# Two more places for weight loads, each made of two unused halves, in a decoder block on eight cores

## The diff under test

A tenth and an eleventh extra slot are added, for `wo` 0 and `wo` 1 only, each made of two places of 128 x 1024 and loaded by two transfers. Slot 9 is the last fourth of `x_parts` and the tile `hidden`; slot 10 is half of the place of the own tokens' parts (which extra slot 7 holds earlier) and a part of `work`. To free the fourth of `x_parts`, halves of x of which three blocks of four are used are stored without the gap between them, and TensorE's slices follow. Extra slots 2, 4 and 7 enter one unit later than before, and three small tiles of the group B norm move. SyncE waits for what held the new places before; ScalarE waits once more before it writes the own parts, and VectorE before it writes over the first new place.

```diff
--- before.py
+++ after.py
@@ -64,7 +64,7 @@
 TILE_BANK = (7, 6, 7, 6, 6, 6, 6)
 
 B_BACK_COL = (0, 256, 0, 128)
-RAW_RING, EXTRA = 9, 9
+RAW_RING, EXTRA = 9, 11
 SPLIT_RING, WV_RING, LATE_RING = 4, 3, 6
 LEAD_GIVEN_UP = 3
 Y_RING = 3
@@ -192,7 +192,9 @@
             own = w_parts[:, SPLIT_RING, :, :].rearrange("p t c -> p (t c)")\
                 .rearrange("p (k t q) -> p k t q", k=NK, t=2)
         raw_places = sb("raw_in_place_of_parts_or_own", [P, SPLIT_RING + 1, 2048])
-        x_parts = sb("x_parts", [P, 2, 2, 1024], F32R)
+        with nc.sbuf_tensor("x_parts", [P, 2, 2, 1024], F32R) as x_parts:
+            x_flat = x_parts[:, :, :, :].rearrange("p r t c -> p (r t c)")
+        x_place = sb("raw_in_place_of_x_parts", [P, 4096])
 
         rows_hi = own[:, :, :, :].rearrange("p k t q -> p (k t q)").rearrange("p (t c) -> p t c", t=4)
 
@@ -207,7 +209,9 @@
         weighted = ring[:, :].rearrange("p (s h t q) -> p s h t q", s=Y_RING, h=PASS_HEADS, t=2)
         p_hi, p_lo = ([all_probs[:, PASS_COLS * (2 * i + t):PASS_COLS * (2 * i + t + 1)]
                        for i in range(PASSES)] for t in range(2))
-        hid = sb("hidden", [P, 2, 4, 2, NQ], F32R)
+        with nc.sbuf_tensor("hidden", [P, 2, 4, 2, NQ], F32R) as hid:
+            pass
+        hid_place = sb("raw_in_place_of_hidden", [P, 1024])
         hid_cols = hid[:, :, :, :, :].rearrange("p c k t q -> p (c k t q)")
         sp_hi, sp_lo = hid_cols[:, 0:960], spare[:, 0:960]
         work = sb("work", [P, 11264])
@@ -227,7 +231,8 @@
         sq_sum, sq_new = work[:, 10240:11264], work[:, 8192:9216]
 
         o_rows, o_half = work[:, 0:1024], work[:, 1024:2048]
-        o_b, o_sq, o_rs = work[:, 2048:2176], work[:, 2176:2304], work[:, 2304:2432]
+        o_b, o_sq = same_place[:, 2048:2176], same_place[:, 2176:2304]
+        o_rs = sb("b_out_roots", [P, P])[:, :]
         x1g, x1sq = work[:, 0:1024], work[:, 1024:2048]
         up_rows = work[:, 1024:2048].rearrange("p (b c) -> p b c", b=2)
         relu_t, relu_sq = work[:, 2048:2304], work[:, 2304:2560]
@@ -235,7 +240,9 @@
         extra = [work[:, 3072 + 2048 * e:5120 + 2048 * e] for e in range(4)]
         extra += [same_place[:, 0:2048], same_place[:, 2304:4352],
                   work[:, 0:2048], raw_places[:, SPLIT_RING, :], raw_places[:, SPLIT_RING - 1, :]]
-        USED_ONCE = (RAW_RING + 6, RAW_RING + 7)
+        TWO_PLACES = {RAW_RING + 9: (x_place[:, 3072:4096], hid_place[:, :]),
+                      RAW_RING + 10: (raw_places[:, SPLIT_RING, 1024:2048], work[:, 2048:3072])}
+        USED_ONCE = (RAW_RING + 6, RAW_RING + 7, *TWO_PLACES)
         ident = sb("ident", [P, P])
         halves = sb("halves", [P, NQ])
         ident_r = sb("ident_r", [P, P], F32R)
@@ -261,8 +268,9 @@
 
 
 
-        AFTER = {3: 10, 1: 21, 0: 29, 2: 46, 4: 45, 5: 51, 6: 24, 7: 31, 8: 8}
+        AFTER = {3: 10, 1: 21, 0: 29, 2: 47, 4: 46, 5: 51, 6: 24, 7: 32, 8: 8}
         EXTRA_FIRST = {e: UNIT["wk", 4] + later for e, later in AFTER.items()}
+        EXTRA_FIRST.update({9: UNIT["wo", 0], 10: UNIT["wo", 1]})
         START = {u: RAW_RING + e for e, u in EXTRA_FIRST.items()}
         SLOT, BEFORE, held = [], [], []
         for u in range(len(UNITS) + 1):
@@ -277,10 +285,16 @@
                 held.append(u)
         LOADS = [SLOT[:u + 1].count(SLOT[u]) - (SLOT[u] == SLOT[0]) for u in range(len(SLOT))]
 
+        def raw_loaded(u):
+
+            return s_raw[SLOT[u]], 32 if SLOT[u] in TWO_PLACES else 16 * LOADS[u]
+
         def raw_half(half):
 
             kind, i, h = half
             part = h if unit_of(half)[0] != "xb" else 0 if kind == "xt" else 1
+            if SLOT[UNIT[unit_of(half)]] in TWO_PLACES:
+                return TWO_PLACES[SLOT[UNIT[unit_of(half)]]][part]
             return raw_of(UNIT[unit_of(half)])[:, 1024 * part:1024 * part + 1024]
 
         def key_tile(n):
@@ -397,9 +411,13 @@
                 done = (s_w, plain)
             MULTIPLIED[kind, i, h] = done
 
+        def three_blocks(half):
+
+            return half[0] == "xk" or half[0] == "xt" and half[1] >= 4
+
         def split_cols(half, t):
 
-            if half[0] == "xk" or half[0] == "xt" and half[1] >= 4:
+            if three_blocks(half):
                 return t.rearrange("p (f c) -> p f c", f=2)[:, :, 0:3 * P]
             return t
 
@@ -408,7 +426,11 @@
             kind, i, h = half
             if kind in ("xt", "xk"):
                 x = X_NUM[half]
-                return x_parts[:, x % 2, :, :], X_ORDER[x - 2] if x >= 2 else None
+                replaced = X_ORDER[x - 2] if x >= 2 else None
+                if three_blocks(half):
+                    place = x_flat[:, 1536 * (x % 2):1536 * (x % 2) + 1536]
+                    return place.rearrange("p (t c) -> p t c", t=2), replaced
+                return x_parts[:, x % 2, :, :], replaced
             w = W_NUM[half]
             wv, late = w - W_NUM["wv", 0, 0], w - W_NUM["wo", 0, 0]
             if wv < 0:
@@ -534,6 +556,11 @@
                     sp.wait_ge(s_tr, TILES)
                 if u == EXTRA_FIRST[7]:
                     sp.wait_ge(s_backa, 3)
+                if u == EXTRA_FIRST[9]:
+                    sp.wait_ge(s_tri, 2)
+                if u == EXTRA_FIRST[10]:
+                    sp.wait_ge(s_tr, TILES)
+                    sp.wait_ge(s_lo, SPLIT_OF[EXTRA_FIRST[7]])
                 if u == EXTRA_FIRST[8]:
                     sp.wait_ge(*MULTIPLIED["wqac", 11, 1])
                 slot_free(u)
@@ -553,6 +580,10 @@
                         sp.dma_start(raw_of(u)[:, cols], w_down[i][:, cols]).then_inc(s_last[part], 16)
                     continue
                 unit = SOURCE[kind][i % 4 if kind in ("xt", "xk") else i - 4 if kind == "wk" else i]
+                if SLOT[u] in TWO_PLACES:
+                    for part, place in enumerate(TWO_PLACES[SLOT[u]]):
+                        sp.dma_start(place, unit[:, 1024 * part:1024 * part + 1024]).then_inc(s_raw[SLOT[u]], 16)
+                    continue
                 sp.dma_start(raw_of(u), unit[:, 0:2048]).then_inc(s_raw[SLOT[u]], 16)
                 if u == 24:
                     sp.dma_start(given[:, :], smalls).then_inc(s_small, 16)
@@ -595,11 +626,13 @@
                     elif u == len(UNITS) - 1:
                         act.wait_ge(s_last[h], 16)
                     else:
-                        act.wait_ge(s_raw[SLOT[u]], 16 * LOADS[u])
+                        act.wait_ge(*raw_loaded(u))
                     parts, replaced = parts_of(half)
                     if replaced is not None:
                         act.wait_ge(*MULTIPLIED[replaced])
-                    nc.scalar.activation(split_cols(half, parts[:, 0, :]), split_cols(half, raw_half(half)), ACT.Copy)\
+                    hi = parts[:, 0, :].rearrange("p (f c) -> p f c", f=2)
+                    src = split_cols(half, raw_half(half))
+                    nc.scalar.activation(hi if three_blocks(half) else parts[:, 0, :], src, ACT.Copy)\
                         .then_inc(s_hi, 1)
 
             def carried_hi(r):
@@ -827,6 +860,7 @@
                     b_mixed_hi(0)
             out_halves(1)
             split(8)
+            act.wait_ge(s_lo, POS["wo", 1, 0] + 1)
             mixed_hi(1)
             split(4)
             b_norm_root(1)
@@ -914,8 +948,11 @@
                     src = raw_half(half)
                     dve.wait_ge(s_hi, done[0])
                     parts = parts_of(half)[0]
-                    nc.vector.tensor_tensor(split_cols(half, parts[:, 1, :]), split_cols(half, src),
-                                            split_cols(half, parts[:, 0, :]).bitcast(F32), ALU.subtract).then_inc(s_lo, 1)
+                    if half == ("wo", 2, 0):
+                        dve.wait_ge(s_lo, POS["wo", 0, 0] + 1)
+                    hi, lo = (parts[:, t, :].rearrange("p (f c) -> p f c", f=2) if three_blocks(half) else parts[:, t, :]
+                              for t in range(2))
+                    nc.vector.tensor_tensor(lo, split_cols(half, src), hi.bitcast(F32), ALU.subtract).then_inc(s_lo, 1)
 
             def carried_lo(r):
                 dve.wait_ge(s_ch, r + 1)
@@ -1340,6 +1377,8 @@
                                   carried_last[:, r % CARRIED_RING, :, :], False)
                         continue
                     opens = r % NK == 0 and b < (3 if g == "b" else 2)
+                    if r >= NK:
+                        keys = slice(3 * P * (r % 2) + P * b, 3 * P * (r % 2) + P * b + P)
                     last = three(score_psum(g, b), [x[:, t, keys] for t in range(2)], [q[:, :, 0:SEEN[b]] for q in own_q],
                                  opens)
                 last.then_inc(s_sc, 1)
@@ -1467,7 +1506,8 @@
                         last = mm(o[:, :, 0:SEEN[b]], raw_half(("xk", 4 * i + fb // 4, fb // 2 % 2))[:, block_cols],
                                   probs_last[:, i, :, :], False)
                         continue
```

(3 more changed lines are left out.)

## The computation

```
D_MODEL, SEQ, D_FF = 2048, 512, 8192; 16 heads of 128: 6 dilated (A), 4 differential (B), 6 stick-breaking (C)
h = rmsnorm(x, g_attn); proj = h @ w_in                      # w_in  2048 x 6144
out_a = dilated_attention(qa, ka, va, table_a)
out_b = diff_attention(qb, kb, vb, table_b, lam, lam_init, g)
out_c = stick_breaking_attention(qc, kc, vc)
x = x + concat(out_a, out_b, out_c) @ w_out                  # w_out 2048 x 2048
h = rmsnorm(x, g_mlp)
x = x + square(relu(h @ w_mlp_in)) @ w_mlp_out               # 2048 x 8192, 8192 x 2048
out = rmsnorm(x, g_final)                                    # all float32
```

## Where the time went without the edit

| what | value |
|---|---|
| time, median of 3 runs | 754.13 us (735.31 to 761.55) |
| the profiled execution: its own time, span of its slowest core | 738.45 us, 735.7 us |
| busy share of the span: TensorE, VectorE, ScalarE | 87%, 78%, 70% |
| bytes moved, mean rate | 227.69 MB, 309 GB/s |
| chain that ended last, by engine | PE 42%, DMA 34%, DVE 17%, ACT 4% |

### Its profile

How to read it: one execution, slowest core, us unless ns; L and a number is a source line. 1 busy time by engine, 2 the same in 40 slices (tenths; PEclk the granted TensorE clock), 3 DMA queues, 4 the chain that set the end, 5 groups by cost and what they waited for, 6 DMA issues and landing times.

```text
span 735.7 us, 8983 instructions; the slowest of 8 cores (728.0 to 735.7 us)
## 1 busy us (share of the span) xinstructions
PE 641.1 (87%) x3300; PEld 502.6 (68%) x3300; DVE 575.0 (78%) x643; ACT 512.9 (70%) x671; POOL 4.9 (1%) x13
## 2 busy tenths in 40 slices
PE   4799999999999999898788999998777778787784
PEld 1589999999989989865666766665444444554452
DVE  3598844675649798899697999997787788777875
ACT  4587735464767867788577999977766766776664
POOL 0000001000000000000000000000000000000000
PEclk9889989999999999999688899999999999999998
DMA  8999999874897597999999999999999999999991
GB/s 254 343 340 344 331 269 325 285 247 155 294 327 267 198 293 247 345 332 343 349 342 341 335 345 344 341 332 343 346 342 338 342 341 344 343 332 342 342 314 45
DMA packets 32826, 227.69 MB, mean 309 GB/s; under 512 B 3744, under 2 KB 3872, under 8 KB 5712
## 3 DMA queue, kind: packets, MB, share of 16 engines
q1 hardware_dynamic: 31792, 225.10, 90.2%
q10 hardware_dynamic: 992, 2.03, 1.2%
HBM read 226.53 MB, written 0.58 MB: 309 GB/s over the span
## 4 chain that ended last, share of the span: by engine, by line
PE 42%; DMA 34%; DVE 17%; ACT 4%; issue 2%; SPq 0%; ACTq 0%; DVEq 0%
PE bank L1244 41%; DMA raw<-w_down 14%; DMA raw<-w_up 9%; DVE w_parts_and_own L917 8%; DMA queries_and_late_slots<-w_down 5%; DMA work<-w_down 4%; DVE x_parts L917 4%; ACT w_parts_and_own L602 2%; DVE softplus_and_probs L917 2%; DMA raw<-wqb 2%; DVE carried_ring L1108 1%; DVE work L1188 1%; ACT x_parts L602 0%; PE bank L1350 0%; DVE hidden L1198 0%
## 5 line engine op out<-in xcount | busy, mean ns | idle before, releaser
L917 DVE TENSOR_TENSOR w_parts_and_own<-raw,w_parts_and_own 128x1024 fp32r<-128x1024 f32 x149 | 178.1, 1220 | 35.6 <-ACT w_parts_and_own L602 35.3
L602 ACT ACTIVATE w_parts_and_own<-raw 128x1024 fp32r<-128x1024 f32 x149 | 152.6, 1053 | 43.6 <-DMA raw<-w_up 15.7
L1244 PE MATMUL bank<-w_parts_and_own 128*128 128x512 f32 x452 | 135.2, 438 | 28.5 <-DVE w_parts_and_own L917 28.4
L1244 PEld LDWEIGHTS bank<-w_parts_and_own 128*128 128x128 f32 x452 | 85.7, 204 | 69.8 <-DVE w_parts_and_own L917 49.3
L1244 PE MATMUL bank<-w_parts_and_own,hidden 128*128 128x512 f32 x252 | 74.3, 428 | 21.1 <-DVE w_parts_and_own L917 16.7
L917 DVE TENSOR_TENSOR x_parts<-raw,x_parts 128x1024 fp32r<-128x1024 f32 (+1 forms) x69 | 77.4, 1128 | 12.0 <-ACT x_parts L602 11.1
L1244 PE MATMUL bank<-carried_ring,x_parts 128*128 128x384 f32 (+4 forms) x480 | 82.7, 320 | 0.9 <-DVE carried_ring L923 0.7
L1244 PEld LDWEIGHTS bank<-carried_ring,x_parts 128*128 128x128 f32 x480 | 76.1, 196 | 4.8 <-DVE carried_ring L923 1.3
L1244 PEld LDWEIGHTS bank<-w_parts_and_own,hidden 128*128 128x128 f32 x252 | 45.4, 196 | 47.3 <-DVE w_parts_and_own L917 35.5
L602 ACT ACTIVATE x_parts<-raw 128x1024 fp32r<-128x1024 f32 (+1 forms) x69 | 67.1, 978 | 6.8 <-DMA raw<-w_up 4.0
L923 DVE SCALAR_TENSOR_TENSOR carried_ring<-bank,small,carried_ring 128x384 fp32r<-128x384 f32 (+1 forms) x48 | 31.6, 659 | 50.9 <-ACT carried_ring L615 50.9
(11 more groups left out here) (184 smaller groups left out, 877.3 us busy)
## 6 DMA issues: line engine op xcount, KB each, us to landing
raw<-w_up SPq DMA_DIRECT2D x34, 1024.0 KB, 33.2
raw<-w_down SPq DMA_DIRECT2D x33, 1024.0 KB, 31.4
work<-w_up SPq DMA_DIRECT2D x17, 1024.0 KB, 29.9
work<-w_down SPq DMA_DIRECT2D x17, 1024.0 KB, 32.4
raw<-wqac SPq DMA_DIRECT2D x12, 1024.0 KB, 17.4
raw<-wk SPq DMA_DIRECT2D x10, 1024.0 KB, 11.4
raw<-wv SPq DMA_DIRECT2D x10, 1024.0 KB, 9.7
raw<-wo SPq DMA_DIRECT2D x9, 1024.0 KB, 12.1
```

The lines of the kernel that those rows point to most:

```text
L602: nc.scalar.activation(split_cols(half, parts[:, 0, :]), split_cols(half, raw_half(half)), ACT.Copy)\
L917: nc.vector.tensor_tensor(split_cols(half, parts[:, 1, :]), split_cols(half, src), split_cols(half, parts[:, 0, :]).bitcast(F32), ALU.subt ...
L1244: return nc.tensor.matmul(o, a, b, start=start, stop=True, skip_group_check=True)
```

## Expected

The end was taken as the DMA engines' last idle time (281 to 287 us) plus remaining bytes over their rate. Closing that hole gave 754.1 - 4.9 = 749.2 us; forecast 749 us, range 729 to 758.

## Timing with the edit

Run time stayed within half a per cent, down by 0.45%.

Twenty executions of each kernel have medians of 733.58 us after and 737.32 us before. The ratio, which leaves out the seven executions above 750 us, is 0.9955, with a 95% interval of 0.9945 to 0.9965, so the change makes the kernel 3.3 us faster (2.6 to 4.1 us). In some executions the cores of one die were granted a lower clock and took longer (by their times, two of the three executions of before ahead of the prediction were such, 754.13 and 761.55 us), and on the chip of the first set of experiments cores 4 to 7 ran at 0.94 against 0.97 in all of them, so dies are compared with the same die.

A forecast was written before the change was run, and what follows sets the result against it.

The forecast's parts named there:

- the level: Starting time of the kernel before, 754.1 us, from which 4.9 us were taken to give 749.2 us.
- two units: Issues at 258 us: two more units, 2.1 MB or 6.1 us at 341 GB/s, more than the hole.
- the hole: DMA idle time at 281 to 287 us, 61 against 341 GB/s: closing it brings the stream 4.9 us earlier.
- so it should stay filled: Queue after the new slots' single use: 4.9 us shorter, against 10.2 to 11.5 us issue to landing around 360 to 400 us.
- The way to the other side: Second new slot waits for an older unit's split; loads from 258 us come 13 us later, about 762 us; slower by over 2%: 0.05.
- catch up later at no cost: VectorE, limiting at 400 to 475 us, catches up with the stream somewhat later, which costs nothing.

The follow-up runs named there:

- the first set of experiments: Four kernels on one chip beside before (738.52 us): layout alone 739.28, existing slot entering earlier 737.99, change with shorter sum 734.40, before with shorter sum 741.23 us.

## Review

### Why the prediction was only partly right: the stream moved, but its queue ran dry once more, and the level was wrong

**The main cause of the gain.** The kernel ends when its weights have arrived, and they arrive at a constant rate except where the DMA queue runs dry. The two new slots let three more units be issued ahead of SyncE's wait of 12 to 13 us for the output-weight slots (nine instead of six), which closes 4.9 us of idle transfer time. That part was forecast and holds, though with two units: the third had a free slot in before too and had only stood behind another in SyncE's order. 61 GB/s in the six microseconds of before became 345 and 347 GB/s at the same step. The packed layout and moved tiles alone, without the slots, changed nothing (726.2 against 726.1 us on cores 0 to 3).

**Where the rest went: a queue said to stay filled did not.** The forecast took the hole, 4.9 us, as the gain; measured were 3.3 us (interval 2.6 to 4.1). It had seen that the new slots are gone after one use and that the queue is then 4.9 us shorter, and had held against that 10.2 to 11.5 us from issue to landing for transfers of 360 to 400 us, "so it should stay filled". This is the step that failed: the loss at the next wait was put at nothing. Those transfers were issued behind the wait that matters, not ahead of it, and their times are no spare, as they include the transfer itself. Less 4.9 us they would be 5.3 to 6.6 us, while a load that the changed kernel issued at 249.94 us, to engines that had been busy for only 53% of 248 to 250 us, still took 5.0 us. The load that the kernel before issued as the wait ended took only 8.7 us.

SyncE stops for 10 us at about 360 us, while ScalarE and VectorE are at the residual and the norm and split nothing. The last transfer ahead of that wait landed 16.2 us after its issue, so the queue of before outlasted the wait by 6.2 us; with 4.8 us less, at 11.4 us, it outlasted it by 1.5 us. The two issued next took 7.0 us to land in the median, although only that little was queued ahead, so the spare was not enough: the engines idled for 1.9 us in the profile of after and for 2.8 us in a second one, taken on another chip. 4.9 - 1.9 is 3.0 us, near what was measured. That this second hole costs its full length is shown: with VectorE's reductions ahead of it done twice, the wait grew from 9.9 to 12.5 us, the idle time on that core from 3.1 to 5.4 us, and the ratio to the kernel before went from 0.9961 to 1.0009. With most of the reductions left out instead, the hole closed and the die means fell by 3.8 and 4.6 us against before, while the same shortening in the kernel before gave nothing (0.1 us less, 0.4 us more).

The eight cores together bear it out. The transfer time missing in a stretch is 1 less the DMA share, summed over windows of 2 us; the table has its mean over the cores of one profiled execution of each kernel, how much less than in before the two stretches miss together, and how much shorter the measured time is (against before on the same chip).

| kernel | us missing at 268 to 290 us | at 340 to 400 us | us less missing than before | us less time than before, cores 0 to 3 and 4 to 7 |
|---|---|---|---|---|
| before | 4.7 | 1.0 | | |
| the change | 0.4 | 2.3 | 3.0 | 3.3 (slowest core) |
| the change, second chip | 0.4 | 3.5 | 1.8 | 2.0, 2.6 |
| the change, most of the reductions left out | 0.4 | 1.2 | 4.1 | 4.6, 3.8 |
| the change, reductions twice, second chip | 0.4 | 6.6 | -1.3 | -1.3, -1.2 |

The missing time of before is from one chip in all rows, and still the two last columns agree to within 0.8 us.

**The level was wrong, and by more.** The forecast of 749 us was 754.1 - 4.9, and 754.1 us is the median of only three executions that spread from 735.31 to 761.55 us; over twenty the kernel before takes 737.32 us. The level was thus 16.8 us too high, so that 749 us, set against the time that the kernel really has, stands for a slowdown, where it became faster. The profile in hand had said so: its own execution took 738.45 us. From there the same 4.9 us would have given 733.5 us, against 733.58 us measured, but that closeness is luck and no merit of the size, which was 1.6 us too large.

**The way to the other side**, a kernel that gets slower, was that the second new slot would wait for an older unit and hold up the queue for 13 us. It did not come: the loads into the new slots and the three behind them were issued from 250.3 to 255.2 us, with one stop of 2.1 us ahead of the second slot, while the queue held more than that (the loads issued just ahead of the stop landed 6.4 and 7.6 us after their issue). That VectorE, the limit at 400 to 475 us, would catch up later at no cost holds as far as the profile shows: the transfers of 400 to 700 us stay at a share of 1.00.

**What was not foreseen at all** is that an early issue alone gains next to nothing. Letting a slot that is dead anyway enter two units earlier, in the kernel before, left 1.4 us of a first hole of 4.8 us on the core looked at, and yet the time stayed (737.99 against 738.52 us; by dies 0.4 and 0.9 us less): the unit was missing from the next opening of slots on, and 3.9 us of idle time came up in 282 to 298 us. So what makes the gain is capacity across the stretch of waits, not the early issue of a unit.

It stays open whether closing the second hole in a kernel that computes the full sum would bring the full 4.9 us. The 3.8 and 4.6 us with the shortened sum point that way, but it was not timed beside the plain change. Why the second hole was deeper on the second chip (3.5 against 2.3 us missing) is open too.

### What to carry to other kernels

In this kernel the end is the last moment at which the transfer queue was empty, plus the remaining bytes over the rate; that holds as long as the engines behind can follow the stream. To price more prefetch, list all long waits of the issuing engine, and for each the landing of the last transfer issued ahead of it less the end of the wait; a gain at one wait is taken from the spare of every later one, if the extra slots are gone by then. The spare is read load by load at the wait itself; medians over a stretch hide it. A slot used earlier without one more slot mostly moved the hole here. And a forecast in microseconds starts from a level that more than three executions support, or from that of the profiled execution itself.

### What the runs showed of the hardware that was not expected

In these traces a lower clock of TensorE cost time ahead of the last empty queue and none behind it. In the kernel with the layout alone, core 6 was granted 0.89 of the 2.4 GHz level in 60 to 130 us (a mix of its two levels) and core 2 1.00. TensorE was busy throughout on both, but did 449 matmuls on core 6 (first line) and 498 on core 2 (second line):

```profile
60.00:130.00 70.00, 70.00 (x449) 65.83 (x449) 42.33 (x55) 38.52 (x55) 3.09 (x1) 0.89 0.98 314
...
60.00:130.00 70.00, 70.00 (x498) 66.28 (x497) 44.85 (x62) 40.08 (x62) 3.09 (x1) 1.00 0.98 315
```

The hole of core 6 then lies at 284 to 288 us instead of 270 to 278 us, and its span is 736.3 us against 724.6 us. In the changed kernel on the second chip core 4 was granted 1.00 in 60 to 250 us and 0.90 only later, and ends with the others (724.1 us, of 723.1 to 727.1; over all executions of that kernel there, the 18 core spans at 0.93 to 0.94 have a mean of 724.6 us, the 76 at 0.97 or more 724.7 us):

```profile
400.00:700.00 300.00, 259.94 (x977) 178.96 (x977) 256.51 (x241) 228.95 (x255) 0.00 (x0) 0.90 1.00 340
```

The rate of a saturated stage was not the same in all profiles, from the first slices on: 341 GB/s in before and 337 GB/s in after at 600 to 700 us, 340 GB/s in the change on the second chip, so the change is not the cause. With 227.69 MB a difference of 1% is 7 us, twice the gain, so single profiles of two chips don't show a change of this size. The Trainium skill, "DMA: Bandwidth & Descriptors", section "Specifications", puts the limit of HBM at about 358 GB/s per core; the eight cores, all streaming at once, had 340 to 341 GB/s in before and 335 to 337 GB/s in after over 475 to 700 us.
